# A hybrid encoder layer on eight cores: copies of the near tokens, token room freed at other units, one more weight slot, and four chunks computed in three products instead of one

### Which function is being tuned?

```python
def reference(x, ...):                       # x (1, 512, 2048) float32
    h = rmsnorm(x, norm1_g)
    u = h @ w_in                             # 2048 -> 5120: value | gate | q | k | v
    a_out = conformer_conv_group(u[..., :2048], ...)   # silu(LN(conv31(value * sigmoid(gate))))
    b_out = dilated_attention_group(u[..., 2048:], ...)
    x = x + concatenate([a_out, b_out], -1) @ w_out    # 2048 -> 2048
    h2 = rmsnorm(x, norm2_g)
    u = depthwise_conv_seq(h2 @ w_up, ffn_dw_w, ffn_dw_b)   # 2048 -> 2 * 5632
    return x + (silu(u[..., :5632]) * u[..., 5632:]) @ w_down
```

### Which lines change?

- ScalarE and VectorE copy the 96 near positions of `h_high` and `h_low` into `near_high` and `near_low` at unit 9 (eight copies of 128x384). The chunks of q's second half and the split chunks of value and gate read these copies. So the token room waits for the k chunks and the first q half only.
- The last k chunk goes two places forward in the order.
- Of the eight plain value and gate chunks, the four of `kg` 1 and 3 are split; `h_plain` is kept for `kg` 0 and 2.
- One more one-time slot, `S_ROWS`, lies where `mixed` was; one w_out chunk is fetched into it, after eleven later chunks.
- The roots and turns of k come some units earlier, the layer norm's way back with its Silu (`LN_BACK`) two units later; some buffers are placed elsewhere. The ring slot's limit and the early splits of the first two row units are changed to fit.

```diff
-    plan += [value[0][0], gate[0][0], value[0][1], gate[0][1], k[1][3]]
-    plan += [value[0][2], gate[0][2], value[0][3], gate[0][3]]
+    plan += [value[0][0], gate[0][0], k[1][3]]
+    for kg in range(1, 4):
+        plan += [value[0][kg], gate[0][kg]]
...
+ROWS_CHUNK, ROWS_AFTER = C_OUT + 10, C_OUT + 21
...
+PLAIN_KG, SPLIT_KG = (0, 2), (1, 3)
...
-    return chunk[0] in ("value", "gate") and chunk[1] == 1 or chunk[0] == "v"
+    return chunk[0] in ("value", "gate") and chunk[1] == 1 and chunk[2] in PLAIN_KG or chunk[0] == "v"
+
+
+def reads_near(chunk):
+
+    return chunk[0:2] == ("q", 1) or chunk[0] in ("value", "gate") and not is_plain(chunk)
 
 
 def tokens_read(chunks, kg):
 
-    return 2 * max(at for at, chunk in enumerate(chunks) if chunk[0] in ("k", "q", "value", "gate")
-                   and not is_plain(chunk) and chunk[2] == kg) + 2
+    return 2 * max(at for at, chunk in enumerate(chunks) if chunk[0] in ("k", "q")
+                   and not reads_near(chunk) and chunk[2] == kg) + 2
...
-            early = {2 * C_MIX: 2 * C_MIX - 6, 2 * C_MIX + 1: 2 * C_MIX - 5}
-            return [n for n in early if early[n] == u] + [u + LEAD] * (u + LEAD not in early and not late_split(u))
+            return [u + LEAD] * (not late_split(u))
...
+                elif slot == S_ROWS:
+
+                    sp.wait_ge(unit_done, 2 * C_OUT)
...
-                fetch(c)
+                if c != ROWS_CHUNK:
+                    fetch(c)
+                if c == ROWS_AFTER:
+
+                    fetch(ROWS_CHUNK)
...
+                if u == NEAR_COPY:
+                    act.wait_ge(h_high_ready, DT)
+                    for kg in range(KC):
+                        activate(near_high[kg][:], h_high[:, KC * kg:KC * (kg + 1), NEAR:NEAR + GROWS].bitcast(F32), ACT.Copy
+                                 ).then_inc(near_high_ready, 1)
...
+                if u == NEAR_COPY:
+                    dve.wait_ge(h_low_ready, DT)
+                    for kg in range(KC):
+                        v.tensor_copy(near_low[kg][:], h_low[:, KC * kg:KC * (kg + 1), NEAR:NEAR + GROWS].bitcast(F32)
+                                      ).then_inc(near_low_ready, 1)
...
-        LN_TURN, LN_BACK = (76, 77), 82
+        LN_TURN, LN_BACK = (76, 77), 84
...
+                    elif reads_near(plan[u // 2]):
+                        pe.wait_ge(near_high_ready, KC)
+                        pe.wait_ge(near_low_ready, KC)
+                        at, half = slice(at.start - NEAR, at.stop - NEAR), KC // 2 * (u % 2)
+                        dst = side[:, bank, :] if stage == "q" else glu_bank(i, bank)
+                        done = multiply(u, dst[0:at.stop - at.start, :], lambda j: near_high[kg][:, half + j, at],
+                                        lambda j: near_low[kg][:, half + j, at], first, last)
```

More of the change, by code:

```diff
@@ L163 @@
 S_KEYS, S_MIXED, S_PROBS, S_PLAIN, S_TABLES, S_CONV = range(S_TOKENS + 8, S_TOKENS + 14)
-S_SPARE, S_RING = S_CONV + 1, S_CONV + 2
-SLOTS = S_RING + 1
-FREED = {S_KEYS: 54, S_MIXED: 60, S_PROBS: 2 * C_OUT - 4, S_CONV: 2 * C_OUT - 4,
+S_SPARE, S_RING, S_ROWS = range(S_CONV + 1, S_CONV + 4)
+SLOTS = S_ROWS + 1
+ROWS_CHUNK, ROWS_AFTER = C_OUT + 10, C_OUT + 21
+FREED = {S_KEYS: 54, S_MIXED: 60, S_PROBS: 2 * C_OUT - 4, S_CONV: 2 * C_OUT - 1,
          S_TABLES: 58, S_PLAIN: 2 * C_MIX, S_SPARE: 2 * C_MIX + 1, S_RING: 2 * C_MIX - 16}
+PLAIN_KG, SPLIT_KG = (0, 2), (1, 3)
 def is_plain(chunk):
-    return chunk[0] in ("value", "gate") and chunk[1] == 1 or chunk[0] == "v"
+    return chunk[0] in ("value", "gate") and chunk[1] == 1 and chunk[2] in PLAIN_KG or chunk[0] == "v"
+def reads_near(chunk):
+    return chunk[0:2] == ("q", 1) or chunk[0] in ("value", "gate") and not is_plain(chunk)
 def tokens_read(chunks, kg):
-    return 2 * max(at for at, chunk in enumerate(chunks) if chunk[0] in ("k", "q", "value", "gate")
-                   and not is_plain(chunk) and chunk[2] == kg) + 2
+    return 2 * max(at for at, chunk in enumerate(chunks) if chunk[0] in ("k", "q")
+                   and not reads_near(chunk) and chunk[2] == kg) + 2
 RING_USES = 2
@@ L189, in ring_plan @@
     last = max(c for c in range(CHUNKS) if slots[c][0] == S_RING)
-    lent = sum(u < 2 * C_MIX for u in halves)
+    lent = sum(u < FREED[S_RING] for u in halves)
     back = sum(u < 2 * last + 2 for u in halves) + 2
@@ L196, in ring_plan @@
         order.append(at)
-        ring.append((at, users[at], n >= back and users[at] is not None and users[at] < 2 * C_MIX <= u and at == SPLITS - 1))
+        ring.append((at, users[at], n >= back and users[at] is not None and users[at] < FREED[S_RING] <= u and at == SPLITS - 1))
         users[at] = u
@@ L211, in slot_plan @@
     for c in range(CHUNKS):
+        if c == ROWS_CHUNK:
+            plan.append((S_ROWS, 1, None))
+            continue
         slot = min(free, key=lambda n: (free[n], n))
@@ L220, in slot_plan @@
     return plan
-RESIDUAL_AFTER = C_OUT + 25
+RESIDUAL_AFTER = C_OUT + 26
 def hybrid_encoder_layer(nc, x_t, x_tok, x_rows, w_in, w_out, w_up, w_down, params, consts, out):
@@ L232, in hybrid_encoder_layer @@
     ring, ring_last = ring_plan(plan, slots)
-    ring_from = max(u for n, u in enumerate(split_units) if ring[n][0] == SPLITS - 1 and u < 2 * C_MIX) + 1
+    ring_from = max(u for n, u in enumerate(split_units) if ring[n][0] == SPLITS - 1 and u < FREED[S_RING]) + 1
     assert ring_from <= FREED[S_RING]
@@ L303, in hybrid_encoder_layer @@
         mixed, e = place("mixed", [P, KC, HEADS, 2, HALF_Q], F32, r)
+        place_slot(S_ROWS, r)
         e = r + 2 * (e - r)
@@ L318, in hybrid_encoder_layer @@
         assert e <= o
-        h_plain, e = place("h_plain", [P, DT, GROWS], F32, o)
+        h_plain, near_high, near_low, e = {}, {}, {}, o
+        for kg in PLAIN_KG:
+            h_plain[kg], e = place(f"h_plain{kg}", [P, KC, GROWS], F32, e)
+        for kg in SPLIT_KG:
+            near_high[kg], e = place(f"near_high{kg}", [P, KC, GROWS], F32R, e)
+        near_low[3], e = place("near_low3", [P, KC, GROWS], F32R, e)
         o = max(e, place_slot(S_PLAIN, o))
@@ L334, in hybrid_encoder_layer @@
         bias, o = place("bias", [P, S], F32, r)
+        x_sums, _ = place("x_sums", [P, 2, S], F32, o)
         probs, o = place("probs", [P, 2, S], F32, o)
+        q_sq, _ = place("q_squares", [P, NCOL], F32, o)
         gate_sig, o = place("gate_sigmoid", [P, NCOL], F32, o)
@@ L340, in hybrid_encoder_layer @@
         r = o
+        near_end = r
+        for kg in PLAIN_KG:
+            near_high[kg], near_end = place(f"near_high{kg}", [P, KC, GROWS], F32R, near_end)
+            near_low[kg], near_end = place(f"near_low{kg}", [P, KC, GROWS], F32R, near_end)
         glu_rows, o = place("glu_rows", [P, NCOL], F32, r)
@@ L343, in hybrid_encoder_layer @@
         conv, o = place("conv", [P, CT, QROWS], F32, o)
-        q_sq, _ = place("q_squares", [P, C], F32, o)
-        x_sums, _ = place("x_sums", [P, 2, S], F32, o)
         conv_rows, o = place("conv_rows", [P, C], F32, o)
         tap_prod, e = place("tap_products", [P, 2, THIRD_Q, TAPS], F32, o - 4 * C)
-        o = max(o, e)
+        near_low[1], e = place("near_low1", [P, KC, GROWS], F32R, e)
+        o = max(o, e, near_end)
         e = place_slot(S_CONV, r)
@@ L398, in hybrid_encoder_layer @@
             "x_squared", "x_added", "h_high_ready", "h_low_ready", "h_plain_ready"))
+        near_high_ready, near_low_ready = sem("near_high_ready"), sem("near_low_ready")
         stats_made, newton_step = sem("stats_made"), sem("newton_step")
@@ L437, in hybrid_encoder_layer @@
         H_PLAIN = 10
+        NEAR_COPY = 9
         K_OUT = [unit_after("k", b) - 1 for b in range(2)]
@@ L443, in hybrid_encoder_layer @@
         CONV_BIAS = (67, 75)
-        TABLES = {39: (1, ACT.Sqrt), 46: (2, ACT.Sigmoid), 50: (3, ACT.Exp), 62: (4, ACT.Sigmoid)}
+        TABLES = {36: (1, ACT.Sqrt), 46: (2, ACT.Sigmoid), 50: (3, ACT.Exp), 62: (4, ACT.Sigmoid)}
         Q_END = [unit_after("q", j) for j in range(2)]
@@ L447, in hybrid_encoder_layer @@
         Q_SCALE = [Q_END[0] + 1, Q_END[1] + 1]
-        K_SQUARE, K_PREP, K_ROOT, K_SCALE, K_TURN = 13, (16, 39), (17, 40), (17, 44), ((25, 26), (50, 51))
+        K_SQUARE, K_PREP, K_ROOT, K_SCALE, K_TURN = 13, (16, 35), (17, 37), (17, 44), ((22, 25), (50, 51))
         SCORE = [[28, 29, 31, 34], [52, 54, 56, 58]]
         PROBS = [[29, 32, 36, 39], [55, 57, 59, 61]]
-        LN_TURN, LN_BACK = (76, 77), 82
+        LN_TURN, LN_BACK = (76, 77), 84
         HEADS_OUT = [unit_after("v", b) for b in range(2)]
@@ L530, in fetch @@
                     sp.wait_ge(unit_done, tokens_read(plan, (slot - S_TOKENS) // 2))
-                    sp.wait_ge(h_plain_ready, 1)
+                    sp.wait_ge(h_plain_ready, len(PLAIN_KG))
+                    sp.wait_ge(near_high_ready, KC)
+                    sp.wait_ge(near_low_ready, KC)
                 elif slot == S_KEYS:
@@ L802, in _ @@
```

(20 more changed lines are left out.)

### What does the profiler show before the change?

How to read it: one execution, slowest core, us unless ns; L and a number is a source line. 1 busy time by engine, 2 the same in 40 slices (tenths; PEclk the granted TensorE clock), 3 DMA queues, 4 the chain that set the end, 5 groups by cost and what they waited for, 6 DMA issues and landing times.

```text
span 677.2 us, 8300 instructions; the slowest of 8 cores (668.8 to 677.2 us)
## 1 busy us (share of the span) xinstructions
PE 657.4 (97%) x3048; PEld 445.4 (66%) x3048; DVE 543.4 (80%) x697; ACT 515.9 (76%) x782; POOL 38.8 (6%) x28
## 2 busy tenths in 40 slices
PE   9999999999999999999999999999999999998977
PEld 5877777774499986555666666665666666654553
DVE  3796974775737336899789989999999999988986
ACT  4786455674543676689988888999999999888874
POOL 0000000004737000000000000000000000000000
PEclk9999999999999998888888889999999999999989
DMA  8969573699999999999999999999999999999992
GB/s 222 331 212 292 190 241 122 206 332 341 348 344 336 325 315 328 337 323 324 321 306 322 348 340 348 342 322 340 343 347 344 323 344 344 343 347 325 343 341 90
DMA packets 30101, 208.09 MB, mean 307 GB/s; under 512 B 3499, under 2 KB 3627, under 8 KB 5675
## 3 DMA queue, kind: packets, MB, share of 16 engines
q1 hardware_dynamic: 30061, 207.56, 91.8%
HBM read 207.02 MB, written 0.52 MB: 306 GB/s over the span
## 4 chain that ended last, share of the span: by engine, by line
PE 56%; DVE 20%; DMA 10%; ACT 10%; issue 3%; POOL 1%; ACTq 0%
DVE w_low L924 14%; PE side L1244 7%; PE side L1246 7%; PE side L1245 7%; PE acc L1244 7%; PE acc L1245 7%; PE acc L1246 7%; DMA w_raw<-w_up_dram 5%; ACT w_high L609 5%; DMA w_raw<-w_down_dram 5%; PE acc L1498 4%; PE side L1466 2%; ACT up_conv L609 2%; PE acc L1452 2%; DVE up_conv L1067 1%
## 5 line engine op out<-in xcount | busy, mean ns | idle before, releaser
L924 DVE TENSOR_TENSOR w_low<-w_raw,w_high 128x1024 fp32r<-128x1024 f32 x343 | 403.2, 1221 | 60.9 <-ACT w_high L609 60.1
L609 ACT ACTIVATE w_high<-w_raw 128x1024 fp32r<-128x1024 f32 (+1 forms) x345 | 352.9, 1059 | 74.9 <-PE acc L1246 38.3
L1244 PE MATMUL side<-w_high,h_high 128*66 128x512 f32 (+1 forms) x416 | 169.2, 407 | 2.6 <-DVE w_low L924 2.6
L1245 PE MATMUL side<-w_low,h_high 128*66 128x512 f32 (+1 forms) x416 | 168.1, 404 | 0.0
L1246 PE MATMUL side<-w_high,h_low 128*66 128x512 f32 (+1 forms) x416 | 167.8, 403 | 0.0
L1244 PEld LDWEIGHTS side<-w_high,h_high 128*66 128x66 f32 (+1 forms) x416 | 59.7, 143 | 44.0 <-DVE w_low L924 8.4
L1246 PEld LDWEIGHTS side<-w_high,h_low 128*66 128x66 f32 (+1 forms) x416 | 59.6, 143 | 39.9
L1245 PEld LDWEIGHTS side<-w_low,h_high 128*66 128x66 f32 (+1 forms) x416 | 59.7, 143 | 36.5
L1498 PE MATMUL acc<-w_high,hidden_parts 128*128 128x512 f32 x176 | 75.2, 427 | 8.2 <-DVE w_low L924 8.0
L1498 PE MATMUL acc<-w_low,hidden_parts 128*128 128x512 f32 x176 | 71.6, 407 | 0.0
L1498 PEld LDWEIGHTS acc<-w_high,hidden_parts 128*128 128x128 f32 x176 | 34.7, 197 | 25.2 <-DVE w_low L924 16.7
(11 more groups left out here) (154 smaller groups left out, 702.1 us busy)
## 6 DMA issues: line engine op xcount, KB each, us to landing
w_raw<-w_up_dram SPq DMA_DIRECT2D x88, 1024.0 KB, 16.4
w_raw<-w_down_dram SPq DMA_DIRECT2D x43, 1024.0 KB, 25.7
w_raw<-w_in_dram SPq DMA_DIRECT2D x39, 1024.0 KB, 12.5
w_raw<-w_out_dram SPq DMA_DIRECT2D x16, 1024.0 KB, 25.9
x_raw<-x_t_dram SPq DMA_DIRECT2D x8, 512.0 KB, 15.8
w_raw<-x_tok_dram SPq DMA_DIRECT2D x4, 1024.0 KB, 22.8
w_raw<-w_in_dram SPq DMA_DIRECT2D x2, 512.0 KB, 8.1
w_raw<-w_down_dram SPq DMA_DIRECT2D x2, 512.0 KB, 29.6
```

What stands on the lines that cost most here:

```text
L609: return nc.scalar.activation(*args, **kwargs)
L924: v.tensor_tensor(low_half(n), raw(u // 2)[:, HALF * half:HALF * (half + 1)], high_half(n).bitcast(F32), ALU.subtract).then_inc(w_low_read ...
L1244: mm(bank, high(j), wh, start=first and j == 0, stop=False)
L1245: mm(bank, high(j), wl, start=False, stop=False)
```

### How fast was the old version?

| | before |
|---|---|
| time, median of 3 runs | 677.21 us (675.16 to 678.37) |
| the profiled execution | 678.99 us, span 677.2 us on core 2 |
| spans of the eight cores | 668.8, 671.1, 677.2, 674.8, 672.6, 673.1, 675.8, 675.2 us |
| mean granted clock of the eight cores | 0.995, 0.997, 0.953, 0.953, 0.997, 0.995, 0.956, 0.953 |
| busy on core 2: TensorE / VectorE / ScalarE | 657.4 / 543.4 / 515.9 us |
| DMA on core 2 | 208.09 MB, mean 307 GB/s |
| plain matmuls of value and gate (`h_plain`, 8 chunks) | x64, 29.5 us in all |
| one `w_low` (half a chunk) on VectorE / one `w_high` on ScalarE | 1221 ns / 1059 ns |

### What happened to the run time?

New time over old: 1.0114, so slower.

| | before | after |
|---|---|---|
| time, median of 5 runs | 676.91 us (674.73 to 678.37) | 684.13 us (683.64 to 684.28) |
| ratio, 95% interval | | 1.0114 (1.0095 to 1.0133) |
| spans of the cores | 668.8 to 677.2 us | 677.5 to 682.0 us |
| first / last high product of w_out begins on core 3 | 253.0 / 304.0 us | 258.8 / 304.6 us |
| fetched on core 3, 75 to 300 us | 65.94 MB | 62.89 MB |

The account below looks back on a forecast made before the run. DMA and, in between, slower-clocked cores' own engines bound the kernel by turns. Carried chunks (6 us) and TensorE (up to 4 us) sum to 6 to 10 us, less 1 to 2 us: about 7 us, so 670 us, between 663 and 677.

Parts of the forecast that it names:

- about two chunks, 6 us, can be carried through: At 300 to 400 us on the slowest cores, nearly full slots let only about two chunks, 6 us, reach the end.
- The early lead: By 130 us, token slots freed 12 to 16 units earlier put four more chunks under way, 12 us of DMA time.
- the 9.2 us that a w_up chunk took to land: In 300 to 400 us a chunk lands 9.2 us after issue, three chunks' worth, so slots are nearly full there.
- the work after them starts up to 4 us earlier: On TensorE, four chunks cost 10.1 us as three products against 14.7 us plain, so later work starts up to 4 us earlier.
- The matmul count: The four split chunks on TensorE are 48 matmuls at 0.21 us, 10.1 us.
- the rival I had named: Split chunks put 9.8 us on busy VectorE; TensorE waits for `w_low`, weight slots turn later: 681 us; slower given chance 0.07.
- DMA is the limit of the last third: DMA engines nearly always busy from about 130 us; ScalarE waits 14.6 us for weights after 570 us.
- the early DMA idle time: Between 75 and 130 us, 25 us in which nothing is fetched, because only four slots turn.
- the split stretch was the danger: Strongest way to a slower kernel: four split chunks load VectorE where it is already busy for 16.01 of 20 us.
- The extra slot: The added slot is used once and was counted as nothing.

### Why was the prediction wrong?

The forecast was 670 us, faster by about 7 us; measured were 684.13 us, slower by 1.14% (0.95 to 1.33%).

**The main cause.** TensorE began the token rows 6 us late (190.0 us, before 184.0). Splitting the last value and gate chunks put their `w_high` and `w_low` in the queues of ScalarE and VectorE right before those of the token rows. VectorE finished the rows' `w_low` at 189.6 us, and the `probs_t_low` behind it at 189.85 us, where TensorE needed both at 184.3 us; before that TensorE had waited 2.7 us for the softmax. With all eight chunks plain again, and the first two row units split early again, the kernel took 678.46 us (ratio 1.0009), and with those eight plain and nothing but 68 useless matmuls put before the rows, which made them begin at 190.0 us as in the changed kernel, it took 683.31 us (ratio 1.0131). TensorE's lateness at this place is thus sufficient for the whole loss. With all eight plain and only the early split of the row units lost, the ratio was 1.0028, so that part is small.

**Why it reaches the end.** From 300 to 600 us the DMA engines run without a gap in the changed kernel and in all its variants, at 339 to 341 GB/s, and 83% of the changed kernel's chain of waits after 560 us is weight transfers. The end is therefore set by how many bytes are in by about 300 us. These are set by slots: a fetch waits until a chunk before it has been used. In the stage of rows and v (190 to 259 us) TensorE uses 12 chunks in 69 us, 5.7 us each, while a saturated DMA needs 3.1 us for one; so here the fetches catch up, fill every slot and then follow TensorE. The changed kernel had 62.89 MB in (from 75 us on) where the kernel before had 65.94: 3.05 MB at 0.34 MB per us are 9.0 us. By the mean of the eight cores it is 2.69 MB and 7.9 us, and 7.7 us (0.0114 x 677) were lost. In the changed kernel and its variants together, a core had 0.35 MB less in by 300 us for each microsecond that its w_out began later.

**The step that failed first: "about two chunks, 6 us, can be carried through" of the early lead.** The token slots come free 10 to 16 units earlier (not 12 to 16), and this was to bring the fetches ahead and the end forward. The early lead itself came, and larger than said: 15.76 MB instead of 9.81 between 75 and 130 us on core 3, 17.5 us of DMA time at 340 GB/s where 12 were forecast. None of it reached the end. With all chunks plain, the kernel with early token room took 678.46 us and the one with late room 678.47 (each ratio known to 0.1%), with 66.13 and 66.04 MB in by 300 us. I had read the room left in the slots from the 9.2 us that a w_up chunk took to land at 300 to 400 us. That is after the bottleneck and on a core with a granted clock of 0.81: the four cores with that clock had 8.7 to 9.3 us, the other four of the same execution 12.2 to 14.4 us. The stretch that decides is 200 to 240 us, where the kernel before was still filling its slots (DMA share 0.99) and just came to their end: 0.96 at 240 to 260 us. A lead that arrives earlier only waits there: the share fell to 0.62 with all chunks plain, and to 0.59 in the changed kernel.

**The step that failed second: "the work after them starts up to 4 us earlier".** The four split chunks were to take less of TensorE's time than plain ones. The matmul count was right (48; they began 0.23 us apart in the changed kernel, so 11.1 us where 10.1 were reckoned), but split chunks are shorter only if their `w_low` is there. This was the rival I had named, 9.8 us more on VectorE in a stretch where it was 80% busy, with 681 us. Its first step, TensorE waiting for `w_low`, is the one measured; its place is narrower: not all the added split work hurts. With the two earlier chunks split, the last four plain and the early split of the row units kept, the kernel took 677.83 us (ratio 0.9997). I gave it a chance of 0.07 because I weighed VectorE's mean share of the stretch and not its queue: what counts is which instruction stands behind the new ones, and when it is due.

**A cost I had not counted.** After waiting 5.7 us TensorE ran the first 5 us of the rows at a granted clock of 0.50, the 1.2 GHz level; a product of 264 columns then began every 0.22 us, and every 0.12 us afterwards. 23 of them cost 2.3 us more than at the full level:

```profile
184.00:190.00 6.00, 0.34 (x3) 0.08 (x1) 6.00 (x7) 1.32 (x3) 3.63 (x2) 0.85 1.00 313
190.00:195.00 5.00, 5.00 (x23) 5.00 (x24) 2.91 (x4) 0.97 (x2) 1.52 (x1) 0.50 0.98 333
195.00:201.00 6.00, 6.00 (x52) 6.00 (x52) 0.00 (x0) 2.80 (x6) 3.05 (x2) 1.00 1.01 344
```

(The clock is the column before the last two; it is 0.50 in the second row.) The Trainium skill, "TensorE: Matmul & The Clock Gate", Part 1, says that this gate passes half of the clock pulses after idleness, at 1.2 GHz; the row with 0.50 agrees.

This slow start explains why the changed kernel came to w_out 2.3 us after the kernel with the useless matmuls, though both began the rows at 190.0 us: that one did not idle before them.

**What was right.** DMA is the limit of the last third, the early DMA idle time was there to be filled, and the split stretch was the danger. The extra slot counted as nothing: no run took it away alone, but with all chunks plain all remaining parts together are within 0.25%.

**What stays open.** With all chunks plain, w_out begins earlier than in the kernel before: by 3.6 us on core 3 (249.4 against 253.0 us), by 2.1 us in the mean of the eight cores. But 0.19 MB more are in by 300 us on core 3 and 0.20 MB less in the mean, and the kernel is not faster. At 0.34 MB per us, 1.2 MB and 0.7 MB more would be expected. The granted clock of 0.81 on core 3 of the kernel before is not the reason: cores 0, 1, 4 and 5 of the same execution kept 1.00 in that stretch and had as much in, 65.94 to 66.68 MB. Another order of slots (the later limit of the convolution's slot, the row slot) may be; it was not tried alone. It is also open why early and late room end at the same bytes: with late room the DMA engines of the all-plain kernel were busy all the time from 200 to 300 us (share 1.00), so there was nothing left there for an earlier TensorE to gain. The split of the last two value and gate chunks was not tried alone either: that it is these two is found by elimination.

### What carries over to other kernels?

When fetches wait for slots and the last part of a kernel is bound by DMA, an idle stretch early on is worth filling only if the slots are not full at some later point before the saturated part: find the first stretch in which the fetches follow the consumer, and ask what moves the consumer there. In such a kernel a microsecond of lateness of the consumer in that stretch costs a microsecond at the end, although DMA "sets" the end. And work moved from one engine to another must be judged by the queue it enters: two split chunks eight units ahead of a deadline were free, two more right before it, with the deadline's own split started later, cost 1%.

### What did the runs show of the hardware?

- Eight cores that fetch at once with 1 MB transfers: core 3 reached 339 to 341 GB/s from 300 to 600 us in the changed kernel and its variants, and every core of the changed kernel 339 or 340 GB/s. The Trainium skill, "Perfetto Trace Analysis", section "Engine Utilization", gives 358 GB/s as one core's share of HBM when both cores of a pair use it; the rows stay 5% under that.
- The granted clock of cores 2, 3, 6 and 7 was 0.81 from about 255 to 400 us in the profiled execution of the kernel before, and 1.00 on the other four; on core 3 of the changed kernel it was 1.00 in the same stretch. The four cores at 0.81 ended last, at 674.8 to 677.2 us, the others at 668.8 to 673.1 us. Yet other executions of that kernel in which all eight cores had a mean clock of 0.98 or more took 674 to 679 us too, so a cost of the lower clock to the whole kernel is not shown.
- A run of 68 matmuls of 264 columns took 8.6 us, 0.126 us each, with a duration of 283 ns in the profile: durations overlap, and only the spacing prices a matmul.
